# Leaving the 16 lead tokens out behind the recurrence, and splitting the retention at token 256

## The chip, the cores and the metric

The kernel runs on one core of one Trainium2 chip. Its engines are called by the names of the profile: PE is TensorE (matmuls), PEld its weight loads, DVE is VectorE, ACT is ScalarE, POOL is GpSimd, SP is SyncE, which here only issues DMAs. The metric is the device time of one execution in microseconds (us); lower is better. All arithmetic that matters here is in float32.

## The reference, cut to what matters

One layer of a decoder trunk is computed for a prompt of 16 learned lead tokens ("meta tokens") and 512 tokens, and for 8 sample tokens, 536 token columns in all. The lead tokens are needed for the states of both branches, but their own output rows are dropped at the end.

```
xp = concatenate([meta, x_prompt])            # 16 + 512 tokens
proj = rmsnorm(x) @ w_in                      # RWKV columns | retention q, k, v, g | gates A, B
# branch A: RWKV-7, a recurrence over all tokens with a state per head
# branch B: retention, 4 heads, key and value width 128, decay gamma_h
scores = einsum('bihd,bjhd->bhij', q, k) * decay      # decay = gamma ** (i - j), causal
intra  = einsum('bhij,bjhv->bihv', scores, v)
cross  = einsum('bihd,bhdv->bihv', q, s0) * q_dec     # s0: the state of all tokens before the chunk
merged = sigmoid(gA) * (A @ w_branch_a) + sigmoid(gB) * (B @ w_branch_b)
x = x + merged @ w_out
x = x + hier_moe(rmsnorm(x))                  # 16 experts, 2 of them for each token
y_prompt = rmsnorm(xp[:, 16:])                # the lead tokens' rows are dropped
```

The states and the last shifted columns are outputs too.

## The kernel before, in words

Activations lie in the on-chip memory with channels on the 128 partitions and the T = 536 tokens along the columns, as two halves of HT = 268 columns (`cols(hf)`). A product is a group of matmuls, one for each block of 128 input channels, with a 128x128 weight block and 268 columns; every float32 matmul shows as two instructions in the trace. `order()` writes one list of steps, STEPS, and each engine walks the same list in order and does its part of each step; so an engine that waits in a step holds up its later steps. A step whose name begins with `j_` is a job: PE fills a PSUM bank, and an ACT or DVE instruction reads it out and frees the bank (`s_free`); PE waits in `open_job` until the bank's last user has been read.

The stages, with their place in the profiled execution:

- 0 to 28 us: norm, first projections.
- 28 to 165 us: seven pairs of projection tiles (`one_of_seven`, line 1416), each pair as seven products on block sums, a Strassen scheme. The block sums of the tokens, `t1n`, `t2n`, `t3`, `t4`, are made once by DVE (`tk` steps). Between these products stands the retention: for head h, `j_vt`, `j_kt`, `j_t4` transpose v and k to token rows (k scaled by its decay to the end), `j_score` (line 1505) makes a block of k by q scores, DVE multiplies it by the decay, and `att` (line 1517) multiplies the values by it. `RB` lists the blocks: query columns 0 to 255 against key blocks 0 and 1, then query columns 256 to 527 against key blocks 0 to 4, seven blocks per head. `at_slot` sets how many products lie between them. SP turns q and k by row-swapping copies (`turned`), DVE makes the rotation (`rope`); POOL spreads values for the sample tokens (`rs_v`).
- 165 to 264 us: seven more pairs, for the RWKV columns; the inputs of the recurrence are made beside them. SP copies `t3` to `t3f` (line 1193), out of the way of what comes next; POOL's zeroing of `vals`, DVE's `st0` and the fill products wait for that copy.
- 264 to 520 us: the RWKV recurrence, nine chunks of 64 tokens. Its own steps are many small matmuls (`wk_a`, `wk_x` line 1608, `wk_t` lines 1618 and 1621, `wk_r`, ...) with DVE steps between them. PE's time between them is filled (`take`) with the gate projections: `j_proj` of the first gate pair (`whole`, line 1361), seven pairs by the Strassen scheme (`fill_part`, line 1397) with the same sums `t1n`, `t2n`, `t3f`, `t4` of the same columns, and the products of branch B (`branch`, line 1374). DVE adds up weight sums (`fs`) and reads out some jobs. `j_sx` is a job of the sample tokens, in the bank that the next fill product opens.
- 520 to 628 us: group norm of branch A, its projection (`j_ba`) and `w_out` (`j_out`), both line 1755, all tokens in two halves; then the router.
- 628 to 799 us: the experts on gathered rows, 12 passes of 128 slots whatever the routing, expert weights streamed by DMA (lines 2681 and 2715), then the final norm and the stores.

Of the kernel before, what the change touches and what calls it, by code (L numbers as in the profile page):

```python
# [28 lines left out]
QT = HT // 4  # L29
PAST = 4096  # L30
# [19 lines left out]
LATER = HT - EARLY * P  # L50
# [28 lines left out]
for _name, _w in [("ident", P), ("bones", P), ("ones", P), ("tri", P), ("reset", TP), ("lev", len(LEVELS) * H),  # L79
# [4 lines left out]
                  ("sdiag", 2), ("fold", NB), ("cos", T), ("sin", T), ("dec", RH * TP), ("dend", TT * RH)]:  # L84
# [7 lines left out]
def constants():  # L92
# [22 lines left out]
    put("dend", np.stack([np.where(tok < TP, np.exp(np.maximum(TP - 1 - tok, 0) * g), 0) for g in lg], 2))  # L115
    put("reset", np.broadcast_to(np.arange(TP) % C != 0, (P, TP)))
# [15 lines left out]
    put("valid", tok < T)  # L132
    put("slot", np.broadcast_to(np.arange(SLOTS), (P, SLOTS)))
    put("more", np.broadcast_to(np.arange(1, ROUNDS) * CAP, (P, ROUNDS - 1)))
    put("split", np.repeat(np.stack(np.broadcast_arrays(p[:, None], np.arange(TT)[None] - UNUSED // P), 2)[:, :, None], 2, 2))
# [20 lines left out]
RS_AT, U_AT, U_SUMS = (1, 3), (4, 6), 6  # L156
PARTS = {"j_proj": 4, "j_f": 2, "j_bb": 2}
# [25 lines left out]
UNITS = [(p, p + 1, 0, HT) for p in range(NP)] + [(0, 2, HT, SEQ), (2, 4, HT, SEQ), (0, NP, SEQ, T)]  # L183
VAR = [(0, NP, 0, HT), (NP, NP + 2, HT, SEQ), (6, 7, SEQ, T)]
# [14 lines left out]
def order():  # L199
# [251 lines left out]
def hybrid_step(nc, I, O):  # L451

    with ExitStack() as ctx:
# [51 lines left out]
        o_smp = at(512, RH, P)  # L505
# [74 lines left out]
        moved = [x[:, :, 0:HT] for x in (r_f, k_f, b_f, kk_f)]  # L580
# [14 lines left out]
        def fill_t(j):  # L595

            return [t1n, t2n, t3f, t4] if j < 4 else moved

        def fill_out(j, side, hf):
            m = FILL[j][side]  # L600
            return merged[:, m - GB0, cols(hf)] if m >= GB0 else sga[:, m - GA0, cols(hf)]
# [116 lines left out]

# [2342 lines left out]
```

## Time and profile before

| | us |
|---|---|
| median of 3 runs | 797.3 (796.42 to 797.69) |
| the profiled execution | 800.4, of which 798.7 is its span |
| PE busy | 764.8 (96%), 8504 instructions |
| DVE busy | 423.3 (53%) |
| ACT busy | 210.0 (26%) |
| mean granted TensorE clock | 0.985 of full speed |
| chain that ended last, by engine | PE 86%, DVE 5%, DMA 5% |

The profile is of one execution, by the engines' own instruction records. The chain that ended last is followed back from the last instruction; an engine with most of that chain sets the time. Busy time of pipelined matmuls overlaps, so the pace of PE is read from starts.

### The profile page before, as it was taken

What the parts mean: (1) busy time and instruction counts of PE and PEld (TensorE: products, weight loads), DVE (VectorE), ACT (ScalarE), POOL (GpSimd) and SP (SyncE); (2) the same over time, 40 slices, a digit from 0 to 9 for tenths busy, and PEclk for the clock granted to TensorE, in tenths of its full rate; (3) what the DMA queues carried; (4) which work ended last, traced back from release to release, by engine and by line L of the source; (5) the groups of instructions that cost most, each with busy time, mean ns of one, the idle gap of its engine ahead of it and who ended that gap; (6) DMA issues with size and microseconds to landing.
All of it is one profiled execution on the core that took longest, in us unless ns stands there. A gap on an engine that the chain in (4) does not pass through costs nothing.

```text
span 798.7 us, 19935 instructions
## 1 busy us (share of the span) xinstructions
PE 764.8 (96%) x8504; PEld 531.5 (67%) x8504; DVE 423.3 (53%) x849; ACT 210.0 (26%) x491; POOL 50.0 (6%) x70
## 2 busy tenths in 40 slices
PE   7999999999999999999999999999999679999995
PEld 5887787787767867777777777777888533333331
DVE  4956667688777655556555565356214431111146
ACT  4222222254523303212221333220031401111135
POOL 0000000000000000010000000000000011221221
PEclk9999999999999999999999999999999879999998
DMA  9552432421212101122341102073925689999965
GB/s 331 181 201 83 147 121 89 177 105 61 98 54 81 53 29 57 44 69 61 112 130 55 55 30 81 2 281 157 395 113 211 221 304 406 395 392 388 377 216 216
DMA packets 38150, 131.41 MB, mean 165 GB/s; under 512 B 6179, under 2 KB 16547, under 8 KB 33200
## 3 DMA queue, kind: packets, MB, share of 16 engines
q1 hardware_dynamic: 32560, 115.75, 38.7%
q0 software_dynamic: 5504, 14.40, 6.0%
q8 instruction: 68, 1.11, 0.6%
q14 instruction: 18, 0.15, 0.1%
HBM read 110.99 MB, written 18.73 MB: 162 GB/s over the span
## 4 chain that ended last, share of the span: by engine, by line
PE 86%; DVE 5%; DMA 5%; issue 1%; ACT 1%; SPq 1%; POOL 0%; POOLq 0%; DVEq 0%; ACTq 0%
PE psum L1416 21%; PE psum L1397 12%; PE psum L1755 10%; PE psum L2681 9%; PE psum L2715 4%; PE psum L1374 4%; DVE arena L2104 3%; PE psum L1361 2%; PE psum L1349 2%; PE psum L1608 2%; PE psum L1621 1%; PE psum L2661 1%; PE psum L1618 1%; PE psum L1579 1%; PE psum L1530 1%
## 5 line engine op out<-in xcount | busy, mean ns | idle before, releaser
L2104 DVE TENSOR_TENSOR arena<-arena 128x512 f32<-128x512 f32 (+14 forms) x316 | 172.5, 546 | 48.1 <-ACT arena L1854 31.6
L1416 PE MATMUL psum<-arena 128*128 128x268 f32 x784 | 189.1, 392 | 0.0
L1416 PEld LDWEIGHTS psum<-arena 128*128 128x128 f32 x784 | 145.3, 189 | 34.7 <-issue 8.2
L1854 ACT ACTIVATE arena<-psum 128x268 f32<-128x268 f32 (+6 forms) x207 | 83.3, 411 | 270.2 <-PE psum L1416 143.5
L1397 PE MATMUL psum<-arena 128*128 128x268 f32 x392 | 104.1, 402 | 0.0
L2104 DVE TENSOR_TENSOR arena<-psum,arena 128x256 f32<-128x256 f32 (+5 forms) x159 | 63.8, 407 | 72.5 <-PE psum L1621 25.3
L1755 PE MATMUL psum<-arena 128*128 128x268 f32 x384 | 91.0, 391 | 1.6 <-DVE arena L2104 1.2
L2681 PE MATMUL psum<-arena 128*32 128x512 f32 (+1 forms) x640 | 87.1, 607 | 0.5 <-DVE arena L2846 0.4
L1755 PEld LDWEIGHTS psum<-arena 128*128 128x128 f32 x384 | 71.1, 189 | 17.7 <-issue 3.3
L1397 PEld LDWEIGHTS psum<-arena 128*128 128x128 f32 x392 | 69.6, 189 | 16.1 <-issue 2.3
L2846 DVE TENSOR_TENSOR arena<-psum,arena 128x256 f32<-128x256 f32 (+2 forms) x38 | 24.3, 663 | 104.6 <-ACT arena L2750 90.9
L1854 ACT ACTIVATE arena<-arena 128x268 f32<-128x268 f32 (+10 forms) x121 | 49.4, 454 | 101.3 <-PE psum L1767 57.7
L2681 PEld LDWEIGHTS psum<-arena 128*32 128x32 f32 (+1 forms) x640 | 25.4, 117 | 58.6 <-issue 58.0
L2107 DVE SCALAR_TENSOR_TENSOR arena<-arena 128x536 f32<-128x536 f32 (+8 forms) x75 | 46.5, 620 | 13.6 <-DMA arena<-arena 6.5
L2715 PE MATMUL psum<-arena 128*32 128x512 f32 (+1 forms) x288 | 40.2, 596 | 0.0
L2107 DVE SCALAR_TENSOR_TENSOR arena<-psum,arena 128x268 f32<-128x268 f32 (+2 forms) x23 | 10.4, 451 | 48.6 <-PE psum L1755 41.8
L1374 PE MATMUL psum<-arena 128*128 128x268 f32 x128 | 34.1, 402 | 0.0
L2104 DVE TENSOR_TENSOR arena<-arena,psum 128x268 f32<-128x268 f32 (+3 forms) x35 | 18.2, 519 | 21.4 <-PE psum L1397 16.9
L2107 DVE SCALAR_TENSOR_TENSOR arena<-arena,psum 128x268 f32<-128x268 f32 x32 | 13.9, 435 | 25.2 <-PE psum L1374 12.9
L2750 ACT ACTIVATE arena<-psum 128x256 f32<-128x256 f32 x12 | 4.6, 384 | 80.6 <-PE psum L2681 80.6
L1303 POOL MEMSET arena<- 64x256 f32 (+1 forms) x18 | 5.5, 312 | 321.5 <-PE psum L1689 182.7
L1374 PEld LDWEIGHTS psum<-arena 128*128 128x128 f32 x128 | 22.5, 189 | 4.5 <-issue 0.4
(229 smaller groups left out, 694.0 us busy)
## 6 DMA issues: line engine op xcount, KB each, us to landing
arena<-in_w_gu SPq DMA_DIRECT2D x16, 2048.0 KB, 18.9
arena<-in_w_in SPq DMA_DIRECT2D x45, 512.0 KB, 4.1
arena<-in_w_dn SPq DMA_DIRECT2D x16, 1024.0 KB, 16.8
arena<-in_w_out SPq DMA_DIRECT2D x2, 2048.0 KB, 14.9
arena<-arena SPq DMA_DIRECT2D x5, 536.0 KB, 6.2
arena<-in_x SPq DMA_DIRECT2D x8, 268.0 KB, 5.6
arena<-arena SPq DMA_DIRECT2D x16, 134.0 KB, 4.4
arena<-in_x SPq DMA_DIRECT2D x1, 2144.0 KB, 16.0
```

Of the source, the lines that this page charges most:

```text
L1349: last = mm(ps, wt[:, i, k, :], xg[:, k, cols(hf)], start=(k == 0), stop=(k == KD - 1))
L1361: last = mm(ps, fill_in(0)[side][:, k // 2, k % 2, :], u[:, k, cols(hf)], start=(k == 0), stop=(k == KD - 1))
L1374: last = mm(ps, bb_tile(m)[:, k, :], ret_o[:, k, cols(hf)], start=(k == 0), stop=(k == NP - 1))
L1397: last = mm(ps, w[:, k // 2, k % 2, :], x[:, k, :], start=(k == 0 and i in (0, 1, 3)), stop=(k == KD // 2 - 1), skip_group_check=i not in ...
L1416: last = mm(ps, w[:, k, :], x[:, k, :], start=(k == 0 and i in (0, 1, 3)), stop=(k == KD // 2 - 1), skip_group_check=i not in (0, 1, 3))
L1755: last = mm(ps, w[:, k, :], x[:, k, cols(hf)], start=(k == 0), stop=(k == nk - 1))
L1854: run(nc.scalar.activation(out, in_, fn, **kw), s)
L2104: run(v.tensor_tensor(out, a, b, op), s)
L2107: run(v.scalar_tensor_tensor(out, a, sc_, b, op0, op1), s)
L2681: last = mm(bank(2 + i % 2)[part], ue[:, i % 2, k, part], w_gu[x % NWE][:, k, :], start=(k == 0), stop=(k == KD - 1))
L2715: last = mm(bank(down_bank(e) + q)[part], hht(e)[:, f, part], w_dn[x % NWE][:, f, 512 * q:512 * q + 512], start=(f == 0), stop=(f == 1))
L2846: v.tensor_tensor(out, x, y, op).then_inc(s, 1)
```

## The change

Behind the recurrence, the 16 lead columns are left out: with T2 = 520 and H2 = 260, `cols2(hf)` takes columns 16 to 275 and 276 to 535. All gate projections, both branch projections, `w_out`, the router and the experts' tables work on these 520 tokens, still in five row tiles (the last has 8 rows instead of 24). The projections up to the recurrence, the retention and the recurrence keep all 536 columns.

Since the halves have moved, the block sums of the tokens no longer serve the gates. They are made anew: four steps `tg` on DVE, 128 x 4 x 260 elements each, in the turn of the loop in which the first chunk is solved. The copy to `t3f` is gone, with the waits for it.

The retention of the queries 256 to 527 no longer scores the key blocks 0 and 1. A block CROSS takes their place: the sum over 256 tokens of k by v (two matmuls of 128 columns), scaled into `mid`, and applied to the decayed q.

Two DMAs of 64 KB put defined values into the 16 lead rows of two DRAM tables, behind `pair(8)` in SP's list.

```
 RS = [0, 2 * P, TP]
+CROSS = -1
...
-        _js = [j for j in range(TT) if j * P < RS[_r + 1]]
+        _js = [j for j in range(TT) if RS[_r] <= j * P < RS[_r + 1]]
+        if _r:
+            _js = [CROSS] + _js
...
-UNITS = [(p, p + 1, 0, HT) for p in range(NP)] + [(0, 2, HT, SEQ), (2, 4, HT, SEQ), (0, NP, SEQ, T)]
+UNITS = [(p, p + 1, META, MID) for p in range(NP)] + [(0, 2, MID, SEQ), (2, 4, MID, SEQ), (0, NP, SEQ, T)]
...
-        at_slot = {1: [0], 2: [1], 3: [2, 3], 4: [4], 5: [5], 6: [6]}
+        at_slot = {k + 1: [k] for k in range(NB_H)}
...
+        tg = [("tg", i) for i in range(4)] if c < 0 else []
...
-        s += [("wk_x", c + 1, 4)] + y + take(TAKES[3])
+        s += [("wk_x", c + 1, 4)] + y + take(TAKES[3]) + tg[0:1]
         s += [("wk_t", c + 1, 4)] + sb + prep(c + 2, ("wk_p", 0)) + take(TAKES[4], 1)
-        s += [("wk_x", c + 1, 8)] + st + prep(c + 2, ("wk_p", 1)) + take(TAKES[5], 1) + so[1:2]
+        s += [("wk_x", c + 1, 8)] + st + prep(c + 2, ("wk_p", 1)) + tg[1:2] + take(TAKES[5], 1) + so[1:2]
...
-        s += [("wk_t", c + 1, 8)] + take(TAKES[6])
+        s += [("wk_t", c + 1, 8)] + tg[2:3] + take(TAKES[6])
...
-            s += [("wk_t", c + 1, 16)] + prep(c + 2, ("wk_p", 3)) + take(TAKES[8], 1) + beside(3) + so[2:3]
+            s += [("wk_t", c + 1, 16)] + prep(c + 2, ("wk_p", 3)) + tg[3:4] + take(TAKES[8], 1) + beside(3) + so[2:3]
...
+        def cols2(hf):
+            return slice(META + hf * H2, META + (hf + 1) * H2)
...
+            for x in (u2_dram, x2_dram):
+                sp.dma_start(x[0:META, :], I["gfrow"][0:META, :]).then_inc(s_load, 16)
...
-            sp.wait_ge(s_shift, SHIFT_TILES - 2)
-            sp.dma_start(t3f, t3).then_inc(s_copy, 16)
...
-                    if j == 1 and i == 4:
-                        pe.wait_ge(s_copy, 16 * (2 * RH + 1))
+                    if j == 1 and i in (2, 3, 4, 6):
+                        pe.wait_ge(s_u, U_GATES + {2: 2, 3: 1, 4: 3, 6: 4}[i])
...
+                    if j == CROSS:
+                        job_read(pe, ("j_vt", h))
+                        job_read(pe, ("j_kt", h))
+                        for t in range(RS[1] // P):
+                            last = mm(job_ps(step, P), kv[:, h, 0, t * P:(t + 1) * P], kv[:, h, 1, t * P:(t + 1) * P],
+                                      start=(t == 0), stop=(t == RS[1] // P - 1))
+                        last.then_inc(s_job, 1)
+                        continue
...
+                elif kind == "tg":
+                    q = quarter2
+                    x1, x2, x3, x4 = fill_t(0)
+                    job_done(dve, ("j_w", len(PAIRS) - 1, SEVEN - 1))
+                    if step[1] == 0:
+                        tt(x1, q["b11"], q["b12"], ALU.subtract, s=s_u)
+                    elif step[1] == 1:
+                        stt(x2, x1, -1.0, q["b22"], ALU.mult, ALU.subtract, s=s_u)
...
+                    if j == CROSS:
+                        tt(score(n_, P, i1 - i0), ret[:, h, i0:i1], cc("dec", RH, TP)[:, h, i0 - P:i1 - P])
+                        job_done(dve, step)
+                        ts(mid, job_ps(step, P), cc("sdec")[:, h:h + 1], None, ALU.mult, s=free)
+                        continue
...
-                    dve.wait_ge(s_copy, 16 * (2 * RH + 1))
+                    job_done(dve, ("j_w", len(PAIRS) - 1, SEVEN - 1))
                     run(v.memset(st[:, 0], 0.0), s_st)
```

In every product behind the recurrence `cols(hf)` became `cols2(hf)` and the job's 268 columns became 260, as in

```
-                    last = mm(ps, bb_tile(m)[:, k, :], ret_o[:, k, cols(hf)], start=(k == 0), stop=(k == NP - 1))
+                    last = mm(ps, bb_tile(m)[:, k, :], ret_o[:, k, cols2(hf)], start=(k == 0), stop=(k == NP - 1))
```

## Rows read from the trace of the kernel before

**Rows 1.** The page, parts 1 and 2: busy time; granted clock in 40 slices.
```profile
PE 764.8 (96%) x8504; PEld 531.5 (67%) x8504; DVE 423.3 (53%) x849; ACT 210.0 (26%) x491; POOL 50.0 (6%) x70
...
PEclk9999999999999999999999999999999879999998
```

**Rows 2.** Windows by stage: length, busy time of each engine, clock, DMA share, GB/s.
```profile
27.88:165.50 137.62, 133.78 (x649) 107.49 (x649) 93.41 (x155) 32.19 (x86) 4.54 (x8) 1.00 0.42 144
...
264.48:297.40 32.92, 32.49 (x550) 23.80 (x549) 19.70 (x47) 5.78 (x16) 1.24 (x4) 1.00 0.16 50
297.40:519.95 222.55, 221.80 (x4904) 170.72 (x4904) 122.25 (x270) 58.88 (x153) 10.47 (x26) 1.00 0.20 63
519.95:542.07 22.12, 20.13 (x141) 14.87 (x140) 13.57 (x30) 3.35 (x7) 0.00 (x0) 1.00 0.81 302
...
644.60:761.80 117.20, 116.70 (x892) 40.82 (x892) 24.95 (x52) 15.90 (x27) 23.94 (x19) 0.98 0.99 382
```

**Rows 3.** Groups by line and shape: count, busy us, mean ns, idle before.
```profile
L1397 PE MATMUL psum<-arena 128*128 128x268 f32 x392 | 104.1, 402 | 0.0
L1755 PE MATMUL psum<-arena 128*128 128x268 f32 x384 | 91.0, 391 | 1.6 <-DVE arena L2104 1.2 <-DVE arena L2107 0.4
...
L1397 PEld LDWEIGHTS psum<-arena 128*128 128x128 f32 x392 | 69.6, 189 | 16.1 <-issue 2.3 <-DVE arena L2104 0.4
...
L1374 PE MATMUL psum<-arena 128*128 128x268 f32 x128 | 34.1, 402 | 0.0
```

**Rows 4.** Timeline of PE in head 0: start, us, instructions; pace from starts.
```profile
55.77 1.08 PE L1505 MATMUL psum<-arena 128*128 128x272 f32 x4
56.69 1.97 PE L1416 MATMUL psum<-arena 128*128 128x268 f32 x8
58.49 0.38 PE L1517 MATMUL psum<-arena 128*128 128x128 f32 x2
58.71 0.62 PE L1505 MATMUL psum<-arena 128*128 128x272 f32 x2
```

**Rows 5.** Chain pieces, then timeline of PE: its waits beside the retention.
```profile
75.56 1.08 DVE arena L2104 x2
...
80.70 4.98 DMA arena<-arena
...
98.36 0.66 PE L1483 MATMUL psum<-arena 128*128 128x128 f32 x4 [1.11 <-DVE arena L2104]
...
122.16 0.60 PE L1479 MATMUL psum<-arena 128*24 128x128 f32 x4 [1.64 <-issue]
...
149.21 1.17 PE L1523 MATMUL psum<-arena 128*128 128x268 f32 x4 [0.80 <-DVE arena L2104]
```

**Rows 6.** Timeline of DVE, then of PE, in the first chunk.
```profile
284.64 0.43 DVE L2104 TENSOR_TENSOR arena<-psum,arena 128x256 f32<-128x256 f32 x1 [1.53 <-PE psum L1621]
...
289.83 0.69 DVE L2104 TENSOR_TENSOR arena<-psum,arena 128x512 f32<-128x512 f32 x1
...
292.55 0.43 DVE L2104 TENSOR_TENSOR arena<-psum,arena 128x256 f32<-128x256 f32 x1 [0.97 <-PE psum L1621]
293.01 0.69 DVE L2104 TENSOR_TENSOR arena<-arena 128x512 f32<-128x512 f32 x1
294.07 0.29 DVE L2104 TENSOR_TENSOR arena<-psum,arena 128x128 f32<-128x128 f32 x1 [0.36 <-PE psum L1608]
...
290.58 1.17 PE L1397 MATMUL psum<-arena 128*128 128x268 f32 x4
...
294.96 0.45 PE L1621 MATMUL psum<-arena 32*32 32x32 f32 x32
```

**Rows 7.** Groups by shape: the DVE operation of the old block sums.
```profile
L2104 DVE TENSOR_TENSOR arena<-arena 128x1072 f32<-128x1072 f32 x2 | 2.6, 1276 | 0.1
```

**Rows 8.** Chain: 64 matmuls of a first and of a later expert pass.
```profile
644.65 9.15 PE psum L2681 x64
...
667.34 6.89 PE psum L2681 x64
```

More of the change, by code:

```diff
@@ L29 @@
 QT = HT // 4
+T2 = T - META
+H2 = T2 // 2
+MID = META + H2
 PAST = 4096
@@ L1355, in whole @@
                 _, m, hf = step
-                ps = job_ps(step) if part else open_job(step)
+                ps = (job_ps(step) if part else open_job(step))[:, 0:H2]
                 side = FILL[0].index(m)
@@ L1360, in whole @@
                 for k in range(2 * part, 2 * part + 2):
-                    last = mm(ps, fill_in(0)[side][:, k // 2, k % 2, :], u[:, k, cols(hf)], start=(k == 0), stop=(k == KD - 1))
+                    last = mm(ps, fill_in(0)[side][:, k // 2, k % 2, :], u[:, k, cols2(hf)], start=(k == 0), stop=(k == KD - 1))
                 if part == PARTS["j_proj"] - 1:
@@ L1367, in branch @@
                 _, m, hf = step
-                ps = job_ps(step) if part else open_job(step)
+                ps = (job_ps(step) if part else open_job(step))[:, 0:H2]
                 if part == 0 and hf == 0:
@@ L1380, in fill_part @@
                 _, j, i = step
-                ps = job_ps(step) if part else open_job(step)
+                ps = (job_ps(step) if part else open_job(step))[:, 0:H2]
                 a, b, s1, s2 = fill_in(j)
@@ L1498, in _ @@
                     pe.wait_ge(s_od, h + 1)
-                    mm(job_ps(step, NB), o_smp[:, h, :], cc("fold"), start=True, stop=True).then_inc(s_job, 1)
+                    mm(job_ps(step, NB), o_smp[:, h % 2, :], cc("fold"), start=True, stop=True).then_inc(s_job, 1)
                 elif kind == "j_score":
@@ L1516, in _ @@
                     job_read(pe, ("j_t4", h))
-                    x = mm(bank(2 + g % 2)[:, i0 - RS[r]:i1 - RS[r]], kv[0:n, h, 1, j * P:(j + 1) * P], score(b, n, i1 - i0),
+                    values = mid if j == CROSS else kv[0:n, h, 1, j * P:(j + 1) * P]
+                    x = mm(bank(2 + g % 2)[:, i0 - RS[r]:i1 - RS[r]], values, score(b, n, i1 - i0),
                            start=first, stop=last_)
@@ L1754, in _ @@
                     for k in range(nk):
-                        last = mm(ps, w[:, k, :], x[:, k, cols(hf)], start=(k == 0), stop=(k == nk - 1))
+                        last = mm(ps, w[:, k, :], x[:, k, cols2(hf)], start=(k == 0), stop=(k == nk - 1))
                     last.then_inc(s_job, 1)
@@ L1790, in _ @@
                                     m = 4 * a + i
-                                    last = mm(bank(7)[32 * i:32 * i + 32, HT:T - EARLY * P], wsel if x else wr[:, m, :],
-                                              few2[:, m, :] if x else u[:, m, EARLY * P:HT], start=(a == 0 and x == 0),
+                                    last = mm(bank(7)[32 * i:32 * i + 32, H2:H2 + LATER], wsel if x else wr[:, m, :],
+                                              few2[:, m, :] if x else u[:, m, META + EARLY * P:MID], start=(a == 0 and x == 0),
                                               stop=(a == 1 and x == 1))
@@ L1881, in _ @@
                         act.wait_ge(s_asm, 3 * len(PAIRS))
-                        f(merged[:, m - GB0, cols(hf)], job_ps(step), ACT.Tanh, scale=0.5, s=free)
+                        f(merged[:, m - GB0, cols2(hf)], job_ps(step, H2), ACT.Tanh, scale=0.5, s=free)
                 elif kind == "j_f" and step[2] not in ADDED:
@@ L1889, in _ @@
                     if i == SEVEN - 1:
-                        f(x, job_ps(step), ACT.Tanh, scale=-0.5, s=free)
+                        f(x, job_ps(step, H2), ACT.Tanh, scale=-0.5, s=free)
                     else:
-                        f(x, job_ps(step), s=free, scale=-1.0 if i == 3 else 1.0)
+                        f(x, job_ps(step, H2), s=free, scale=-1.0 if i == 3 else 1.0)
                 elif kind == "th":
@@ L2163, in _ @@
                     x = fill_out(j, *SPOT[i])
-                    tt(x, x, job_ps(step), ALU.subtract if i == 4 else ALU.add, s=free)
+                    tt(x, x, job_ps(step, H2), ALU.subtract if i == 4 else ALU.add, s=free)
                 elif kind == "fs":
@@ L2359, in _ @@
                     job_done(dve, step)
-                    stt(merged[:, m, cols(hf)], merged[:, m, cols(hf)], 1.0, job_ps(step), ALU.add, ALU.mult, s=free)
+                    stt(merged[:, m, cols2(hf)], merged[:, m, cols2(hf)], 1.0, job_ps(step, H2), ALU.add, ALU.mult, s=free)
                 elif kind == "sm_a":
@@ L2465, in _ @@
                     job_done(dve, step)
-                    stt(u[:, m, cols(hf)], job_ps(step), 0.5, u[:, m, cols(hf)], ALU.mult, ALU.add, s=free)
+                    stt(u[:, m, cols2(hf)], job_ps(step, H2), 0.5, u[:, m, cols2(hf)], ALU.mult, ALU.add, s=free)
                 elif kind == "rt_in":
```

84 lines of the change are left out of this document (50 added, 34 removed).

## The prediction

> **What bounds the kernel now.** I read the page first, then the windows by stage, the groups by shape, PE's timeline for its pace, PE's waits, and last DVE's timeline where new work lands. The page gives PE 96% of the span, DVE 53% [rows 1]. A busy PE need not be a bound PE, so the stages come next: PE is busy in 133.8 of 137.6 us of the retention stage, in 32.5 of 32.9 and 221.8 of 222.6 of the recurrence, in 116.7 of 117.2 of the experts; only the short norm stage, 520 to 542 us, leaves 2.0 of 22.1 idle [rows 2]. So PE's own work sets the time in nearly every stage, and what the change is worth is read from PE's pace, then from the few places where PE waits.
>
> The pace: 8 instructions of 268 columns follow each other in 1.80 us, 225 ns each; 4 of 272 columns in 0.92, 230 ns each; 2 of 128 columns in 0.22, 110 ns each [rows 4]. The slope is (230 - 110) / 144 = 0.83 ns per column, so 8 columns are 6.7 ns per instruction, although the mean duration in the groups is 391 to 402 ns [rows 3]: that one overlaps its neighbours.
>
> **The change part by part.**
>
> *Fill products in the recurrence, 268 to 260 columns.* The Strassen fills are 392 instructions, branch B's 128 [rows 3], the first pair's 64 (two tiles, two halves, eight blocks, two instructions each): 584 x 6.7 ns = 3.89 us. Twelve of them stand in front of the two new stalls below and give nothing: -3.81 us. If the recurrence's chain of small steps were the bound instead, this would be hidden, but PE idles only 0.75 us in its 222 [rows 2]. Bounds -3.0 and -3.9.
>
> *Behind the recurrence.* 384 instructions [rows 3]. The last 320 run with PE busy throughout: -2.13. The first 64 lie in the norm stage, where the chain goes to and fro between PE and DVE; I count half, -0.21. DVE's norm steps there lose 8 columns at 1.19 ns (1276 / 1072 [rows 7]); a dozen in a row give -0.1. Together -2.44, bounds -1.9 and -2.6. The experts' matmuls do not change: 12 passes of 128 slots.
>
> *Retention.* Per head four score and four value instructions of 272 columns go (8 x 0.23 = 1.84 us); two of 272 (0.46) and four of 128 (0.44) come: -0.94. DVE trades two products out of PSUM for one product in the on-chip memory and one of 128 columns; it is not the bound there. What PE keeps of the 0.94 depends on its next wait, and there are three [rows 5]. Head 0: nothing waits between its products (55.8 us on) and 75.6: all kept. Head 1: its score and value products fall between 75.6 and 98.4. That stretch hangs on a chain that starts with DVE's reading of the transposed k at 75.56, goes over SP's copies, a 4.98 us DMA and DVE's rotation, and frees PE's bank at 98.36; its length does not change, so the 0.94 lengthens the wait of 1.11 to 2.05. Nothing kept. Head 2: the scores come before the wait at 122.16 begins to build, the value products behind the DMA that it hangs on: the score half (0.92 - 0.44 = 0.48) is kept, 0.46 goes into the wait (1.64 to 2.10). Head 3: the same with the wait at 149.21 (0.80 to 1.26). Sum -0.94 - 0.48 - 0.48 = -1.90. Bounds -0.94 (head 0 alone) and -3.76 (all). CROSS adds a wait of PE for the reading of `j_kt`; everything of PE stands behind it. It was transposed three steps of 1.8 us earlier, so 5.4 us cover it.
>
> *The new sums (tg).* DVE took 1276 ns for 1072 columns [rows 7], so 1040 take 1.24. Where the four stand decides [rows 6]:
> tg0 fits in the 1.53 us that DVE idles before 284.64: nothing.
> tg1 stands before the reading of `j_sx` (289.83, 0.69 long), which moves to 291.10 to 291.79. The next fill product, at 290.58, opens the bank of `j_sx` and so waits to 291.83: +1.25. What DVE does next moves too, but its step at 292.55 waits for PE anyway and goes to 293.80.
> tg2 follows it, 294.26 to 295.50, then the weight sum that stood at 293.01 (0.69), to 296.22; the `wk_x` step, which would come at 294.07 + 1.25, ends at 296.54. PE's `wk_t` (294.96, now 296.21) needs it, and starts at 296.60: +0.40.
> tg3 makes DVE late for the next chunk by some 0.35 us, which two half fill products (1.8 us) cover; 1.24 if they don't.
> Sum +1.65; bounds 0 and 5.0 (four times 1.24).
>
> *Cost nothing:* the copy to `t3f` and its waits (PE waits for nothing in that stage but 0.4 us); the two DMAs behind `pair(8)`, behind which SP only waits for steps that come later (were `pair(9)` held up by one, the nearest landing is 4.98 us [rows 5]); the tables of 520 tokens; the second pair of sample buffers, read long before they are written again.
>
> **Sum.** -3.81 - 2.44 - 1.90 + 1.65 = -6.5 us. The profiled execution took 800.4 (span 798.7 and 1.7 around it), 3.1 above the median 797.3; on its own scale that is 793.9, and on that of the median 790.8.
>
> **Where rule and rows differ.** In rows 4 the instructions of 128 and of 272 columns load weight blocks of one shape and still differ by more than a factor of two, though a load shows 189 ns [rows 3]. The Trainium skill, page "TensorE: Matmul & The Clock Gate", section "Back-to-back issue gap", has the spacing in a stream of load and matmul pairs set by both of them, not by columns alone. By that the trimmed columns could be worth nothing; the rows speak against it at these sizes.
>
> **The rivals.**
>
> *All covers hold* (13%): the three waits shrink with PE's work, and tg hides. -3.81 - 2.44 - 3.76 = -10.0: 787.3. For it: 32% of DVE's time is free in the retention stage [rows 2]. Against it: the chain named above does not hang on those products.
>
> *The experts' loads set the end* (10%). They start while `w_out` runs, so what is saved behind their start is not saved for them. DMA share is 0.99 at 382 GB/s in the experts' stage, yet PE is busy in 116.7 of 117.2 us [rows 2]. The 2.13 is lost: 792.9.
>
> *A slower clock* (8%). PE's waits grow to 2.05 and 2.10 us. The granted clock reads 9 through the slice of the 1.64 us wait and falls to 8 and 7 at 620 to 660 us, where PE waits for the router [rows 1]; 64 matmuls behind that took 9.15 us instead of 6.89 [rows 8], 2.3 us more. One or two such falls give 793.1 or 795.4. The page named above says in its section "HAM oscillation — how this bites in real kernels" that an idle gap between bursts brings the slow clock back; 1.64 us did not do it here, and no row shows 2.1.
>
> *Weight loads set the pace* (4%). Columns give nothing; per head two instructions fewer, half of them hidden, about -0.9, and the sums +1.65: 798.0.
>
> *The cross product waits* (4%), the slower side. Place: PE in front of CROSS, in each head, for DVE's reading of the transposed k, behind the rotations in DVE's list. Price: what exceeds the cover of 5.4 us, four times. From 1.6 us per head it eats the gain, from 2.0 the kernel is slower; with 2.5 it ends at 800.8. DVE is busy in 68% of that stage, and read k at 75.56 right after its transposition: against it.
>
> **How the numbers follow.** The forecast, 790.8, has 56%, with a range of its own of 789.3 to 792.2; 5% are left for what I have not sized. With all bounds at their good ends the time is 787.0 (tg free), at their bad ones 796.5; 787.4 to 794.6 leaves out about 2 in 10. About 0.2%, 1.6 us, is what can be told from no change. Faster by more: the forecast, full cover, loads, clock and part of the rest, 0.89. Within: weight loads and a bit of the rest, 0.05. Slower: 0.06.
>
> **What would show each step.** Eight instructions of a fill in 1.75 to 1.76 us instead of 1.80 confirm the slope; 1.80 refutes it. The chain from 75.6 to 98.4 should keep its length, with PE's wait at its end at 2 us; if that wait stays at 1.1, the retention gave more. In the first chunk, PE should wait more than 1 us for DVE before the first Strassen fill, and 0.3 to 0.5 before `wk_t` of level 16; none there means that tg is free. A wait of PE in front of the two 128-column CROSS products is the slower rival. A DMA wait of PE among the experts is the loads. The prediction is wrong if PE, 6 us less busy, finds new waits of DVE or DMA in the chunks behind the first.

## The result, and the profile after

The changed kernel takes 791.9 us (median of 7 runs, 789.7 to 794.5) beside 797.7 us for the kernel before (7 runs, 795.0 to 799.0): a ratio of 0.9928, 95% interval 0.9907 to 0.9949, so 5.8 us less. A second series on one chip gave 791.1 and 797.3, ratio 0.9920 (0.9902 to 0.9939). That is faster by more than the 0.2% that can be told from no change; the forecast was 790.8 in a range of 787.4 to 794.6. The profiled execution of the changed kernel took 793.0 us.

The page of the changed kernel, parts 1 and 2, beside [rows 1]:

```profile
PE 754.9 (95%) x8496; PEld 530.4 (67%) x8496; DVE 427.1 (54%) x853; ACT 209.6 (26%) x491; POOL 49.5 (6%) x70
...
PEclk9999999999999999999999999999999889999998
```

PE is 9.9 us less busy and the span is 7.4 us shorter, so some of the work that went has turned into waiting. A table by stage shows where. Its times are differences of starts on PE; the one boundary that is an end is that of the last product of `j_out`. *Retention* runs from head 0's first transposes to the last products of the means of squares; *recurrence* from the last low-rank products to the first product of `j_ba`; *behind* from there to the end of the last product of `j_out`; *router* from there to the first expert product. From the fourth row on they are the experiments told further down.

| kernel | retention | recurrence | behind | router | falls of the clock in the retention | median of runs |
|---|---|---|---|---|---|---|
| before | 120.46 | 261.82 | 101.76 | 23.10 | 0 | 797.7 |
| changed | 121.09 | 261.01 | 99.12 | 21.18 | 1 | 791.9 |
| changed, second profile | 121.61 | 260.15 | 99.12 | 22.64 | 2 | 791.1 |
| `ret_old` | 120.28 | 259.55 | 99.12 | 21.45 | 0 | 792.5 |
| `ret_only` | 118.49 | 261.85 | 101.76 | 21.19 | 0 | 795.5 |
| `kept_busy` | 117.90 | 259.54 | 99.13 | 21.40 | 0 | 789.6 |
| `turn_first` | 113.97 | 259.84 | 99.13 | 22.54 | 0 | 786.7 |
| `turn_ret_old` | 117.17 | 259.58 | 99.12 | 21.57 | 0 | 789.5 |
| `fill_wide` | 121.65 | 263.46 | 99.12 | 21.29 | 2 | 795.1 |
| `tg_late` | 118.55 | 260.13 | 99.11 | 22.85 | 0 | 793.0 |
| `tg_early` | 121.85 | 258.14 | 99.12 | 22.90 | 2 | 789.9 |
| `both` | 113.97 | 258.22 | 99.13 | 21.38 | 0 | 785.3 |

The router's column misleads if the first two rows are read alone: the change leaves that stage as it was in all but the size of the last tile, and it varies by 1.9 us between profiles whatever the kernel (21.18 with the changed kernel, 21.19 with one that has the old columns, 23.10 before). PE waits there for a gather, 5.53 us in the profile of before and 3.65 in that of the changed kernel. So 1.9 of the 7.4 us between these two profiles are no gain of the change. Nor are some 3 us more that lie outside the table. Head 0's first transposes, ahead of which nothing was changed, start at 42.52 us and not 44.00; over the twelve profiles they start between 42.52 and 44.24. And the experts took 143.4 us instead of 144.8, with the clock at 0.50 until 639.5 us, 1.1 us into their products, where before it stood there for the first 4.2 us of them, within the 9.15 us of [rows 8]. Only 2.8 us of the 7.4 lie in the three stages that the change was meant for; what it is worth is read from those stages over several profiles, and from the medians.

**The pace.** Pieces of the chain of the kernel before: the eight products of a fill without and with a change of tile behind them, and a group of 16 from `j_out` (start, length, what):

```profile
300.19 1.81 PE psum L1397 x8
303.61 2.01 PE psum L1397 x8
...
564.21 3.62 PE psum L1755 x16
```

and the same pieces in the changed kernel, with the first experts' group, which answers to [rows 8]:

```profile
300.64 1.76 PE psum L1417 x8
...
304.01 1.95 PE psum L1417 x8
...
561.45 3.51 PE psum L1784 x16
...
638.42 7.59 PE psum L2730 x61
```

1.76 is what was named as the sign of the slope of 0.83 ns per column: 0.05 to 0.06 us less for eight instructions. The 16 lost 0.11 us.

**The first chunk**, from the changed kernel's timeline of DVE, then of PE, beside [rows 6]:

```profile
282.06 1.24 DVE L2133 TENSOR_TENSOR arena<-arena 128x1040 f32<-128x1040 f32 x1
...
283.52 0.43 DVE L2133 TENSOR_TENSOR arena<-psum,arena 128x256 f32<-128x256 f32 x1 [0.23 <-PE psum L1650]
...
288.69 1.24 DVE L2136 SCALAR_TENSOR_TENSOR arena<-arena 128x1040 f32<-128x1040 f32 x1
289.97 0.69 DVE L2133 TENSOR_TENSOR arena<-psum,arena 128x512 f32<-128x512 f32 x1
...
290.71 1.14 PE L1417 MATMUL psum<-arena 128*128 128x260 f32 x4 [1.27 <-DVE arena L2133]
...
295.46 0.45 PE L1650 MATMUL psum<-arena 32*32 32x32 f32 x32 [0.39 <-DVE arena L2133]
```

The first sum lies in DVE's idle time and leaves 0.23 us of it; the second pushes the reading of `j_sx` and PE waits 1.27 us for that bank; the third costs 0.39 us before the level-16 product. The forecast had 0, 1.25 and 0.40.

**The retention.** PE's timeline: head 0's cross product and what follows it, then the waits that answer to [rows 5]:

```profile
54.30 0.61 PE L1528 MATMUL psum<-arena 128*128 128x128 f32 x4
54.74 1.97 PE L1436 MATMUL psum<-arena 128*128 128x268 f32 x8
...
90.19 0.62 PE L1512 MATMUL psum<-arena 128*8 128x256 f32 x8 [2.10 <-DVE arena L2136]
...
96.91 0.66 PE L1503 MATMUL psum<-arena 128*128 128x128 f32 x4 [1.12 <-DVE arena L2133]
...
120.12 0.60 PE L1499 MATMUL psum<-arena 128*24 128x128 f32 x4 [1.98 <-issue]
120.65 3.75 PE L1436 MATMUL psum<-arena 128*128 128x268 f32 x8
...
148.36 1.17 PE L1552 MATMUL psum<-arena 128*128 128x268 f32 x4 [1.25 <-DVE arena L2133]
```

Four 128-column products take the place of four of 272 columns (0.44 us from start to start, 0.92 in [rows 4]), and no wait stands before them. Of the waits of [rows 5], that of 1.11 us is as it was (1.12); the two others have grown, and a wait that was 0.2 us before, in front of head 1's product of queries and sample states, is now 2.10. And behind the one of 1.98 us, eight products take 3.75 us; elsewhere eight of this kind take 1.97 to 2.08. The windows of that stretch show why (length, busy time of each engine, granted clock, DMA share, GB/s):

```profile
118.00:120.00 2.00, 0.14 (x4) 0.00 (x0) 1.93 (x3) 0.00 (x0) 0.00 (x0) 1.00 0.00 0
120.00:121.00 1.00, 0.88 (x5) 0.69 (x6) 0.93 (x4) 0.19 (x1) 0.00 (x0) 0.83 0.00 0
121.00:122.00 1.00, 1.00 (x3) 0.78 (x3) 0.86 (x3) 0.34 (x2) 0.10 (x1) 0.50 0.00 0
...
124.00:125.00 1.00, 1.00 (x7) 0.57 (x5) 0.00 (x0) 0.40 (x1) 0.27 (x1) 0.96 0.03 12
```

PE idled, and right after it the granted clock stood at 0.50, the 1.2 GHz level, until 124 us: 1.67 us lost, nearly all that the retention was to bring.

### The profile page after: what moved, and what is told of

Read it like the earlier page. It is cut to its first block, busy times and chain, and to the rows that moved or that the text cites. A ratio compares the mean times of both kernels' runs of the same rounds, so it can differ in the third digit from the quotient of the medians.

```text
span 791.3 us, 19923 instructions
## 1 busy us (share of the span) xinstructions
PE 754.9 (95%) x8496; PEld 530.4 (67%) x8496; DVE 427.1 (54%) x853; ACT 209.6 (26%) x491; POOL 49.5 (6%) x70
## 3 DMA queue, kind: packets, MB, share of 16 engines
q8 instruction: 68, 1.11, 0.5%
## 4 chain that ended last, share of the span: by engine, by line
PE 85%; DVE 6%; DMA 4%; issue 2%; ACT 1%; SPq 1%; POOL 0%; POOLq 0%; DVEq 0%; ACTq 0%
PE psum L1436 21%; PE psum L1417 12%; PE psum L1784 10%; PE psum L2730 9%; PE psum L2764 4%; PE psum L1394 4%; DVE arena L2133 4%; PE psum L1369 2%; PE psum L1381 2%; PE psum L1637 2%; PE psum L1650 1%; PE psum L2710 1%; PE psum L1647 1%; DVE arena L2136 1%; PE psum L1608 1%
## 5 line engine op out<-in xcount | busy, mean ns | idle before, releaser
L2133 DVE TENSOR_TENSOR arena<-arena 128x268 f32<-128x268 f32 (+13 forms) x322 | 176.6, 548 | 46.5 <-ACT arena L1883 30.4
L1436 PE MATMUL psum<-arena 128*128 128x268 f32 x784 | 190.7, 395 | 0.0
L1883 ACT ACTIVATE arena<-psum 128x268 f32<-128x268 f32 (+7 forms) x207 | 83.0, 410 | 270.1 <-PE psum L1436 144.7
L1417 PE MATMUL psum<-arena 128*128 128x260 f32 x392 | 101.4, 396 | 1.3 <-DVE arena L2133 1.3
L2133 DVE TENSOR_TENSOR arena<-psum,arena 128x256 f32<-128x256 f32 (+7 forms) x151 | 60.5, 405 | 68.2 <-PE psum L1650 23.8
L1784 PE MATMUL psum<-arena 128*128 128x260 f32 x384 | 88.4, 384 | 1.6 <-DVE arena L2133 1.3
L1883 ACT ACTIVATE arena<-arena 128x260 f32<-128x260 f32 (+11 forms) x121 | 49.1, 451 | 98.4 <-PE psum L1796 56.2
L2730 PEld LDWEIGHTS psum<-arena 128*32 128x32 f32 (+1 forms) x640 | 25.2, 116 | 57.3 <-issue 56.7
L2764 PE MATMUL psum<-arena 128*32 128x512 f32 (+1 forms) x288 | 40.2, 595 | 0.0
L2136 DVE SCALAR_TENSOR_TENSOR arena<-psum,arena 128x260 f32<-128x260 f32 (+2 forms) x23 | 10.2, 442 | 46.9 <-PE psum L1784 40.2
L1394 PE MATMUL psum<-arena 128*128 128x260 f32 x128 | 33.3, 396 | 0.0
L2133 DVE TENSOR_TENSOR arena<-arena,psum 128x260 f32<-128x260 f32 (+4 forms) x35 | 18.0, 515 | 20.4 <-PE psum L1417 15.9
L2136 DVE SCALAR_TENSOR_TENSOR arena<-arena,psum 128x260 f32<-128x260 f32 x32 | 13.7, 427 | 24.2 <-PE psum L1394 12.3
L2764 PEld LDWEIGHTS psum<-arena 128*32 128x32 f32 (+1 forms) x288 | 10.8, 115 | 21.3 <-issue 21.3
```

The source lines that it names most:

```text
L1394: last = mm(ps, bb_tile(m)[:, k, :], ret_o[:, k, cols2(hf)], start=(k == 0), stop=(k == NP - 1))
L1417: last = mm(ps, w[:, k // 2, k % 2, :], x[:, k, :], start=(k == 0 and i in (0, 1, 3)), stop=(k == KD // 2 - 1), skip_group_check=i not in ...
L1436: last = mm(ps, w[:, k, :], x[:, k, :], start=(k == 0 and i in (0, 1, 3)), stop=(k == KD // 2 - 1), skip_group_check=i not in (0, 1, 3))
L1784: last = mm(ps, w[:, k, :], x[:, k, cols2(hf)], start=(k == 0), stop=(k == nk - 1))
L1883: run(nc.scalar.activation(out, in_, fn, **kw), s)
L2133: run(v.tensor_tensor(out, a, b, op), s)
```

## The experiments

Every kernel was run beside the kernel before; ratios are to that, with a 95% interval.

### The changed kernel again: `after2`

No edit.

> The changed kernel once more, unaltered, so that the other kernels of this call have it beside them on one chip. Theory of the parts (the sum of the prediction): about 0.992 of the kernel before (6.5 us less), and in a second profile the first-chunk waits (1.2 us before the first Strassen product, 0.4 us before the level-16 product) and the fill slope (8 products 0.06 us shorter) come back to the hundredth. Theory of the clock: in the first profile the recurrent gain of the retention stage was paid back by 3.6 us at the lower granted clock (0.50) right after a wait of 1.98 us for head 2's keys; then runs differ from each other as their granted clock does (0.981 to 0.989 over the seven runs, 794.5 to 789.7 us), and in a second profile that dip is either there (8 products in 3.75 us) or not (2.08 us), with nothing else of the stage moved. Rival: the spread is DMA landing alone; then the clock in the retention stage is 1.00 or dips without regard to the time.

791.1 us, ratio 0.9920 (0.9902 to 0.9939), six runs from 789.7 to 795.4. The first chunk's waits came back as 1.3 and 0.4 us. In the retention there were two falls this time (timeline of PE):

```profile
91.06 1.04 PE L1512 MATMUL psum<-arena 128*8 128x256 f32 x8 [2.40 <-DVE arena L2136]
92.04 3.18 PE L1436 MATMUL psum<-arena 128*128 128x268 f32 x8
...
121.24 0.69 PE L1499 MATMUL psum<-arena 128*24 128x128 f32 x4 [1.99 <-issue]
```

Each stands behind a wait of 2 us or so; this profiled execution was the slowest of its series (795.4 us). The mean granted clock of a run marks it only roughly: `ret_old` shows 0.985 in four of its six runs, which are no slower than the others, since the clock falls in the router's stage too. But wherever a series has runs with a mean of 0.984 or less, they are its slowest: 795.4 us here, 793.4 and 794.5 in the first series, 793.8 and 794.2 in `tg_early`, where the other six lie under 791, and likewise in `fill_wide`, `tg_late` and `ret_only`. The wait at 121 us is that for head 3's rotated keys; the expectation put it down to head 2.

### The old retention in the changed kernel: `ret_old`

```
-        _js = [j for j in range(TT) if RS[_r] <= j * P < RS[_r + 1]]
-        if _r:
-            _js = [CROSS] + _js
+        _js = [j for j in range(TT) if j * P < RS[_r + 1]]
```

> The changed kernel with the second part of the retention computed as before (scores of all earlier tokens, no state at token 256); the lead tokens stay out and the sums stay where they are. Theory of the parts: the split is worth 1.9 us, so this is 1.9 us slower than the changed kernel (about 793.8 us by its 791.9), and the waits of TensorE return to the sizes of before (about 1.1 at head 1's value transposes, 1.64 at head 2's key transposes, 0.80 at head 3's). Theory of the clock: the split only lengthened waits behind which TensorE's clock falls in some executions, and is worth nothing or costs: 791 to 792 us, with a granted clock of 0.988 to 0.989 in more of its runs than the changed kernel. Rival (all covers hold): 3.8 us slower, 795.7 us.

792.5 us, ratio 0.9936 (0.9920 to 0.9953), runs within 1.0 us (791.6 to 792.6). PE's waits, 20 to 165 us (in total, times, longest):

```profile
PE psum L1497 <- issue: 1.4, 1, 1.4
PE psum L1501 <- DVE arena L2131: 1.1, 1, 1.1
PE psum L1550 <- DVE arena L2131: 0.8, 1, 0.8
PE psum L1510 <- DVE arena L2134: 0.2, 1, 0.2
```

The small waits are back, the clock stands at 1.00. In the median the split is worth 1.4 us beside the six runs of `after2` on the same chip and 0.8 beside all thirteen runs of the changed kernel (791.65), neither the 1.9 of the parts nor nothing; the runs of the kernel with the split reach both lower and higher.

### The split alone on the kernel before: `ret_only`

The edits of `RB`, `CROSS`, `at_slot`, `j_score` and the table `sdec`, with the buffers that go with them, and nothing else of the change.

> The kernel before with the retention split alone: all 536 columns, no further sums. Theory of the parts as predicted: 1.9 us less, 795.8 us. Theory of the clock: 1.9 us less in executions without a fall of the clock, up to 1 us more in those with one or two; the median lies 0 to 1.5 us under the kernel before, the spread of its runs is wider than that kernel's, and the profile shows 118.5 us for the retention stage with the clock at 1.00 throughout, or 121 to 122 us with a stretch at 0.50 (before: 120.46 us). Rival (all covers hold): 3.8 us less.

795.5 us, ratio 0.9993 (0.9974 to 1.0013): not to be told from no change by its runs, which spread from 794.2 to 801.6 us, where the kernel before spreads from 795.2 to 799.8. Its median is 1.4 us under that of the kernel before (796.9); two of its twelve runs, 800.1 and 801.6 us, have the lowest mean clocks of the series (0.984 and 0.981). Its profile caught no fall, and there the stage took 118.49 us, 1.97 less than before. The wait for head 3's keys, from PE's timeline:

```profile
119.61 0.60 PE L1484 MATMUL psum<-arena 128*24 128x128 f32 x4 [1.83 <-issue]
120.14 2.08 PE L1421 MATMUL psum<-arena 128*128 128x268 f32 x8
```

1.83 us of waiting, and the eight products behind it at the full pace.

### Idle products in the two longest waits: `kept_busy`

```
                     if kind == "j_t4" and h == RH - 1:
+                        for _ in range(8):
+                            mm(bank(bank_of(step))[0:LASTT, 0:P], ident[:, 0:LASTT], ident, start=True, stop=True)
...
+                    if h == 1:
+                        for _ in range(6):
+                            mm(bank(6, P), ident, ident, start=True, stop=True)
                     pe.wait_ge(s_sn, h + 1)
```

> The changed kernel with idle products put into TensorE's two longest waits of the retention stage: six 128-column products ahead of head 1's product of queries and sample states (where it waited 1.05 to 2.40 us), eight ahead of the transposes of head 3's last tokens (1.91 to 1.99 us); their sums are overwritten, and everything that is waited for stays late. Theory of the clock (the gain of the split is paid back only where the granted clock falls to 0.50 behind such a wait): the clock stays at 1.00 from 84 to 146 us, 8 products behind each wait take 2.08 us and not 3.2 to 3.75, the stage from head 0's first transposes to the last product of the means of squares takes 118.5 to 119.5 us (118.55 in the one profile without a fall, 121.09 to 121.85 in the four with one or more), and the runs' median is 789.5 to 790.5, with none above 792.5. Rival (the long stage comes from late transfers, the low clock only goes with them): stage 121 us or more, median 791 to 792.

789.6 us, ratio 0.9907 (0.9890 to 0.9923), runs 788.9 to 790.6: none in the changed kernel's upper half. PE's timeline, then two windows:

```profile
117.94 1.91 PE L1493 MATMUL psum<-arena 128*24 128x128 f32 x16
120.05 0.62 PE L1502 MATMUL psum<-arena 128*24 128x128 f32 x4 [0.20 <-DVE arena L2139]
```

```profile
118.00:122.00 4.00, 3.80 (x30) 3.03 (x26) 3.70 (x8) 0.53 (x2) 0.15 (x1) 1.00 0.01 4
122.00:126.00 4.00, 4.00 (x24) 3.19 (x24) 2.56 (x4) 0.88 (x3) 0.93 (x2) 1.00 0.18 59
```

Work was only added, and the kernel looks faster by 1.0 to 1.7 us: its ratio of 0.9907 stands beside 0.9920 and 0.9928, with intervals that overlap, and it ran on another chip than `after2`. The stage took 117.90 us, but that alone can't tell the clock from late transfers: the swap that head 1's chain hangs on landed 40.2 us behind head 0's first transposes here, and 41.7 to 42.1 us behind them in the profiles with a fall. Cut at the start of the transposes of head 3's last tokens, the stage shows both:

| kernel | head 0's first transposes to head 3's last tokens | from there to the end of the stage | clock behind that wait |
|---|---|---|---|
| before | 78.16 | 42.30 | 1.00 |
| changed | 77.59 | 43.50 | falls |
| changed, second profile | 78.15 | 43.46 | falls |
| `fill_wide` | 78.15 | 43.50 | falls |
| `tg_early` | 78.45 | 43.40 | falls |
| `ret_only` | 76.67 | 41.82 | 1.00 |
| `tg_late` | 76.72 | 41.83 | 1.00 |
| `kept_busy` | 76.05 | 41.85 | 1.00 |

The second part is 41.8 us in every profile of the split without a fall and 1.6 to 1.7 us longer in every one with it, whatever the first part took: that is the clock's price, and the clock is a cause and not a companion. The rest of the 3.19 us by which this stage is shorter than that of the changed kernel's first profile, 1.54 us, lies ahead and goes with the transfers. That the idle products keep the clock up is not shown by this profile: without the eight, PE would have idled 1.93 us here, from 118.12 to 120.05, and without the six 1.27 us at most, and no profile shows a fall behind waits so short. Its six runs, all with a mean clock of 0.985 or more, fit it.

### The half-swaps first: `turn_first`

```
             kept(0)
-            pair(3)
             turned(RH + 1)
-            kept(1)
-            pair(4)
+            pair(3)
             turned(2)
             turned(RH + 2)
-            pair(5)
+            pair(4)
+            kept(1)
             turned(3)
+            pair(5)
             kept(2)
-            pair(6)
             turned(RH + 3)
+            pair(6)
             kept(3)
```

> The changed kernel with only the order of SyncE's transfers in the retention stage altered: the two half-swaps that the rotation of a head's queries and keys waits for are issued ahead of the 1 MB weight pair and of the 1 MB copy of keys and values to DRAM that stood in front of them. Theory: what absorbed the split's gain at heads 1 to 3 is this transfer chain (in the changed kernel 6.70 us for a swap, issued 3.2 us after the keys of the head before were ready); with it shorter by 3 us or more, TensorE's waits of 2.10 us (head 1's sums of the state samples), 1.12, 1.98 and 1.25 us shrink by at least 3 us together, and no clock dip follows: 787 to 789 us. Rival A: the chain is VectorE's own work (12 us between the swap's landing and the transposes), and it only starts where VectorE is busy anyway: at most 1 us less, 791. Rival B: the weight pair behind the swaps now comes late for its own block: a new wait of TensorE for a transfer, 792 to 794 us.

786.7 us, ratio 0.9864 (0.9845 to 0.9884), 4.4 us under the changed kernel on the same chip. SP's timeline in the changed kernel, where L1166 copies keys and values to DRAM, L1152 loads weights and L1160 swaps halves:

```profile
74.30 0.56 SPq L1166 DMA_DIRECT2D kv_rows<-arena  x1
...
76.97 2.44 SPq L1160 DMA_DIRECT2D arena<-arena  x4
```

and in this one:

```profile
72.20 2.44 SPq L1160 DMA_DIRECT2D arena<-arena  x4
...
76.12 0.57 SPq L1166 DMA_DIRECT2D kv_rows<-arena  x1
```

The chain and DVE's timeline in the changed kernel:

```profile
77.52 6.70 DMA arena<-arena
...
84.31 1.47 DVE L2136 SCALAR_TENSOR_TENSOR arena<-arena 128x536 f32<-128x536 f32 x2 [3.81 <-DMA arena<-arena]
```

DVE waited 3.81 us for the swap there (a piece of 6.70 us in its chain, 4.98 in [rows 5]); here it waits for no transfer in that stretch. Of PE's waits of 2.1, 2.0, 1.3 and 1.1 us one is left, the 1.3 in head 3's stretch, in front of head 2's mean of squares. The stage takes 113.97 us.

### The old retention with the half-swaps first: `turn_ret_old`

Both edits above together.

> The reordered transfers of the run before last (half-swaps first), with the retention's second part computed as before (no state at token 256). Theory (the transfer chain absorbed the split's gain): with the chain out of the way the split's 0.94 us per head shows at the heads behind which TensorE no longer waits, so this is 2.8 to 3.8 us slower than the same order with the split, which was 786.7 us: 789.5 to 790.5. The stage from head 0's first transposes to the last product of the means of squares, 113.97 us with the split, becomes 116.8 to 117.7 us. Rival (the split is worth nothing to the end, all of the 4.4 us came from the clock dips and the waits): 786 to 787 us, stage within 0.7 us of 113.97.

789.5 us, ratio 0.9899 (0.9882 to 0.9917); stage 117.17 us, so the split is worth 3.20 us of that stage and 2.9 us of the median once the chain is out of its way. That is four times 0.94 less the 0.48 that the wait in head 3's stretch still takes (0.8 us here, 1.3 with the split): 3.28. The order of the transfers by itself, without the split, is worth 3.0 us (792.5 to 789.5).

### The fills at 268 columns: `fill_wide`

```
-                ps = (job_ps(step) if part else open_job(step))[:, 0:H2]
+                ps = job_ps(step) if part else open_job(step)
...
-        last = mm(ps, fill_in(0)[side][:, k // 2, k % 2, :], u[:, k, cols2(hf)], ...)
+        x = wide(u_at, k, KD, hf)       # 268 columns from META + hf * H2 on
+        last = mm(ps[:, 0:x.shape[1]], fill_in(0)[side][:, k // 2, k % 2, :], x, ...)
```

> The changed kernel with the moving side of TensorE's products in the recurrence (j_proj, j_f, j_bb: 584 products) put back to 268 columns, eight of them of no use and never read; 18 products stay at 260. VectorE and ScalarE still read 260. Theory (columns set the pace): 566 x 6.7 to 7.5 ns = 3.8 to 4.2 us more than the changed kernel's 791.1 to 791.9, so 795 to 796 us, with 8 products at 2.01 us and not 1.95, and the stretch from the last low-rank product to the first branch product 3.6 to 4 us longer than its 260.1 us. Rival (weight loads or the other engines set the pace): within 1 us of the changed kernel.

795.1 us, ratio 0.9973 (0.9954 to 0.9992). Eight products in the chain, and the recurrence takes 263.46 us, 3.68 more than the 259.78 that four kernels with the sums in the same places average (`after2`, `ret_old`, `turn_first`, `turn_ret_old`):

```profile
302.63 1.81 PE psum L1426 x8
306.05 2.01 PE psum L1426 x8
```

566 products for 3.68 us are 6.5 ns each, 0.81 ns per column. The four kernels differ among themselves by 0.6 us, so the price lies between 3.3 and 3.9 us. Weight loads do not set the pace here: blocks of the same shape were loaded in both.

### The sums moved, first try: `tg_late`

The second sum went to the fourth's place, the third and fourth into the next chunk.

> The changed kernel with three of the four sums of input halves moved later: the second to where the fourth stood, the third and the fourth into the next chunk, still ahead of the products that read them. Theory of the parts: the second and third sum cost TensorE 1.25 and 0.40 us of waiting where they stood and nothing where they go, so 1.65 us less than the changed kernel: 790.2 us, with the wait of 1.27 us before the first Strassen product gone (under 0.1 us) and that of 0.39 us before the level-16 product back to 0.1 or less. Rival A: the sums are paid wherever they stand, since VectorE is behind TensorE through the whole second chunk too: the waits turn up there, same time. Rival B: the wait was of no consequence for the end: same time with the waits gone from the first chunk and found again as a later wait.

793.0 us, ratio 0.9948 (0.9930 to 0.9965); the recurrence took 260.13 us: nothing gained. The timeline of DVE and PE:

```profile
293.69 1.24 DVE L2136 SCALAR_TENSOR_TENSOR arena<-arena 128x1040 f32<-128x1040 f32 x1
...
295.08 1.12 PE L1417 MATMUL psum<-arena 128*128 128x260 f32 x4 [1.25 <-DVE arena L2136]
```

The second sum now stood right ahead of its own reader, `j_f(1, 2)`, and PE waited for it there; for the third it waited 0.29 us in the next chunk. The retention, from PE's timeline:

```profile
90.50 0.62 PE L1512 MATMUL psum<-arena 128*8 128x256 f32 x8 [1.05 <-DVE arena L2136]
...
120.36 0.60 PE L1499 MATMUL psum<-arena 128*24 128x128 f32 x4 [1.91 <-issue]
```

That its runs lie 1 to 2 us above those of the changed kernel is not explained: the stages of its profile, which caught a retention of 118.55 us with no fall of the clock, don't show it.

### The sums in covered places: `tg_early`

```
-        s += [("wk_a", c + 1)] + take(TAKES[0], 1)
+        s += tg[0:1] + [("wk_a", c + 1)] + take(TAKES[0], 1)
...
+  # tg 1 where tg 0 stood, tg 2 where tg 3 stood, tg 3 in the next chunk behind ("wk_x", 1, 4)
```

> The changed kernel with the four sums of input halves at other places of VectorE's queue: the first ahead of the first chunk's first step (1.40 us of idle time follow there, a sum takes 1.24), the second where the first stood (covered with 0.23 us left), the third where the fourth stood (covered), the fourth in the next chunk. When the second was put right ahead of its own reader, TensorE waited 1.25 us for it there, and 0.29 for the third: the price had moved with it. Theory (a sum costs what of it sticks out of an idle gap): the waits of 1.27 and 0.39 us go and none takes their place, 1.65 us less: 789.5 to 790.3 us; the stretch from the last low-rank product to the first branch product is 258.5 us and not 260.1. Rival (VectorE is behind through the whole stretch, a sum is paid wherever it stands): the same time, with the 1.65 us found at other waits.

789.9 us, ratio 0.9897 (0.9880 to 0.9914). PE's waits, 255 to 520 us, are two, both older than the sums:

```profile
PE psum L1637 <- DVE arena L2133: 0.5, 1, 0.5
PE psum L1582 <- DVE arena L2133: 0.5, 1, 0.5
```

The recurrence takes 258.14 us, 1.64 less than 259.78.

### Both orders together: `both`

> The half-swaps first, and the four sums at the covered places: both changes of order together on the changed kernel. Theory: they lie in different stages and add: 786.7 less 1.65, 784.5 to 785.5 us, and the clock stays at 1.00 up to the router. Rival: one of the two gives back what the other gains, 786 to 787 us.

785.3 us, ratio 0.9852 (0.9831 to 0.9874): 12.4 us under the kernel before and some 6 under the changed one. The stages add: 113.97 and 258.22 us. The clock is at 1.00 from 84 to 165 us.

## Why the prediction was right, step by step

*Fill products, -3.81.* Right. Put back, 566 of the 584 cost 3.68 us; at the forecast's 6.7 ns they would have cost 3.79. In the first profile the recurrence showed only 0.81 us less than before, net of the sums, where 2.16 was forecast; two gaps of 0.77 and 0.29 us inside groups of small products, behind which the profile shows no releaser, account for most of it, and the four profiles without them average 2.04. The larger of the two, in PE's timeline of the changed kernel:

```profile
492.52 0.29 PE L1612 MATMUL psum<-arena 64*16 64x16 f32 x10 [0.77 <-issue]
```

What PE stood still for there is open.

*Behind the recurrence, -2.44.* Right, a little small: -2.64 in every profile with 260 columns. 16 products lost 0.11 us (3.62 to 3.51), 6.9 ns each; 384 times that is 2.65. The half that was taken for the 64 products of the norm stage was the wrong guess: from the first of them to the first of the other 320 it was 22.28 us before and 21.84 now, 0.44 less, what all 64 are worth. How much of that DVE's shorter steps gave is not shown.

*Retention, -1.90.* Right as a sum of work and waits, wrong as what a run gets. Where the clock stayed up, the stage was 1.97 (`ret_only`) and 1.91 us (`tg_late`) shorter than the 120.46 of before. Its parts came out a little otherwise than forecast: 0.74 and 0.77 us up to head 2's first transposes (0.94 from head 0, nothing from head 1), then 0.75 and 0.67 up to head 3's last tokens (0.48; that wait grew to 1.83 and 1.91 us, not 2.10), then 0.48 and 0.47 (0.48; the wait there 1.26, as forecast). But the longer waits of the changed kernel sent the clock to 0.50 in four of the five profiles that have all of the change's retention and its order of transfers with nothing put into the waits: seven falls, behind waits of 1.98 to 2.40 us. A fall cost the products behind it 1.5 to 1.7 us; of one at head 1's sample states the wait of 1.12 us behind, which was then gone, took most. The step that failed is the choice of full clock for the whole of the sum; a slower clock stood among the rivals with 8% and should have been a term, since the sum itself forecast waits longer than any row had shown without a fall. In the median the split brought 0.8 to 1.4 us instead of 1.9.

The reason given for head 1, a chain over SP's copies and a transfer, was right: from DVE's reading to head 2's first transposes it took 22.80 us before and 22.70 in `tg_late`. The place of the wait was wrong. The wait at the chain's end stayed at 1.1 us, which the prediction would have read as more gain; the longer wait turned up 7 us earlier, in front of head 1's sample states, on the same chain. And more could have been read from the chain: it waits for a swap that stands behind two transfers nobody is waiting for.

*The sums, +1.65.* Right: 1.27 and 0.39 us in the first chunk, and 1.60 us back when they were moved (259.78 against the mean of 258.14 and 258.22).

*Rivals.* "All covers hold" needs the chain gone: the retention then gives 3.20 us and the sums nothing, as `turn_ret_old` and `tg_early` show, but by another order of transfers and sums. "Weight loads set the pace" fell with `fill_wide`. In its section "Back-to-back issue gap" of the page "TensorE: Matmul & The Clock Gate" the Trainium skill has load and product set the spacing together; here eight columns more or less changed it by 6.5 to 6.9 ns each time. "The cross product waits": no wait stands before any of the four. "The experts' loads set the end": the experts, from the first product to the last, took 144.8 us before and 143.2 to 144.3 with the shorter columns, so no load took the earlier start back.

The total came out near the forecast, 5.8 to 6.2 us instead of 6.5: the clock took, by the medians with and without the split, some 0.5 to 1.1 us, the stretch behind the recurrence gave 0.2 more. That the falls come in some executions only, so that the median lost less than the one or two falls sized among the rivals, was luck and not foreseen.

## What to carry to other kernels

A step that is shortened in front of a wait lengthens the wait; ask not only whether the gain is absorbed but whether the longer wait lets PE's clock fall, and if it does, look for what the wait hangs on before shortening anything else: here the order of the transfers on one queue was worth 4.4 us, more than the split, most of whose gain the old order had swallowed. An added operation costs what of it sticks out of its engine's idle gap, and its reader's place counts as much as its own. Compare stages over several profiles, from a mark inside the program and not by absolute times: a stage that the change does not touch moved by 1.9 us between them, and the start of the retention by 1.7.

## What the runs showed of the hardware that was not expected

In the retention the granted clock fell to 0.50 behind waits of PE of 1.98, 1.99 and 2.40 us in two profiles of the changed kernel, of 2.03 and 2.21 in `fill_wide` and of 2.00 and 2.23 in `tg_early`, and did not behind waits of 1.83 (`ret_only`) and 1.91 us (`tg_late`); behind one of 2.10 us it stayed up in one profile. The section "HAM oscillation — how this bites in real kernels" of the page "TensorE: Matmul & The Clock Gate" of the Trainium skill has an idle gap between bursts bring the slow clock back; the traces agree, at these lengths. Whether fourteen small products in the gaps prevent it is open: `kept_busy` shows no fall and no cost of theirs, but its waits would have been shorter than those. What decides between 2.10 us without and 1.98 us with a fall no run here shows.

The swap that head 1's chain hangs on landed at 84.22, 85.09 and 84.53 us in three profiles with the same retention code and order of transfers (the changed kernel's two and `tg_late`), 41.7, 42.0 and 40.9 us behind head 0's first transposes. PE's wait in front of head 1's sample states was 2.10, 2.40 and 1.05 us in the same order, and 2.21 and 2.23 in `fill_wide` and `tg_early`, where it landed at 41.8 and 42.1: the landing of one transfer does most to decide it. Why that transfer took 6.7 us from its issue in the changed kernel's first profile and 4.6 in `tg_late` no run here shows.
